# Hymba-style trunk layer on 8 cores: the second half's normed x turned by transposing transfers in place of TensorE

## The diff under test

The steps `XT` and `XLD` of the output projection are gone. Each normed row tile of the second half is turned by a transposing transfer that SyncE issues from `xns[1][0]` straight into `XT[1]`; the load of a later row tile of x follows it on the same queue. `NORM t+1` waits on VectorE until the transfer of tile t has landed. The loads of `WQ0`, and with them all that GpSimd issues afterwards, wait until all eight transfers have landed; so does the load of the q bias. From the second tile on, the squares of x are written to the columns of `MIX` that belong to the first row tile, whose products are done, and no longer to `xns[1][0]`. The other lines order reuse of buffers.

```diff
@@ out_steps
-            out.append(("XT", t))
             if t < 8:
                 out.append(("NORM", t + 1))
-            if t < 6:
-                out.append(("XLD", t + 3))
@@ TensorE: q_tile
-                i = j - 1 if s == 0 else 8 + j
-                e.wait_ge(a_xt, i + 1)
-                e.wait_ge(v_xt, i + 1)
+                if s == 0:
+                    e.wait_ge(a_xt, j)
+                    e.wait_ge(v_xt, j)
+                else:
+                    e.wait_ge(l_xt, 16 * j)
@@ TensorE: out_projection
-                    elif st[0] == "XT":
-                        i = 8 + st[1]
-                        e.wait_ge(v_xn, i + 1)
-                        bs = [next_bank("xa", i, a_xt, i + 1), next_bank("xb", i, v_xt, i + 1)]
-                        xt_tile(xns[1][0], bs, i)
@@ ScalarE: sum_squares
-                if s == 1:
-                    e.wait_ge(m_xt, 2 * i)
...
-                e.activation(out=junk if s == 0 else xns[1][0], in_=xs[s][slot], func=AF.Square,
-                             accum_out=sm[:, 0:1]).then_inc(a_ss, 1)
+                if i <= 9:
+                    e.activation(out=junk if s == 0 else xns[1][0], in_=xs[s][slot], func=AF.Square,
+                                 accum_out=sm[:, 0:1]).then_inc(a_ss, 1)
+                else:
+                    e.activation(out=MIX[:, :, 0:128], in_=xs[s][slot].rearrange("p (k n) -> p k n", n=128), func=AF.Square,
+                                 accum_out=sm[:, 0:1]).then_inc(a_ss, 1)
@@ ScalarE and VectorE: out_projection
-                    elif st[0] == "XT":
-                        xt_copy(1, st[1], 8 + st[1])
@@ VectorE: x_norm
+                if i > 9:
+                    e.wait_ge(l_xt, 16 * (i - 9))
@@ VectorE: y_bias
+                if s == 0 and b == 2:
+                    e.wait_ge(v_xn, 17)
@@ GpSimd: out_projection
                     elif st[0] == "WQ0":
                         e.wait_ge(m_y, 32 * s + at_y)
+                        e.wait_ge(l_xt, 128)
                         for h in range(2):
                             load(mk(O_WB + h * 8192, [16, 256], BF16), w_in, 256 * h, l_wq[h], 256)
@@ SyncE: out_projection
-                    if st[0] == "XLD":
+                    if st[0] == "NORM":
                         t = st[1]
-                        e.wait_ge(v_xn, 8 + t - 3 + 1)
-                        x_load(8 + t, t)
+                        e.wait_ge(v_xn, 8 + t + 1)
+                        e.dma_start(out=XT[1][:, :, (t - 1) * 128:t * 128], in_=xns[1][0], transpose=True).then_inc(l_xt, 16)
+                        if t < 6:
+                            x_load(8 + t + 3, t + 3)
                     elif st[0] == "BQ":
-                        e.wait_ge(m_xt, 34)
+                        e.wait_ge(l_xt, 128)
```

More of the change, by code:

```diff
@@ L289, in build_program @@
         l_scr = [sem("l_scr%d" % i) for i in range(2)]
-        l_rs, l_cp = sem("l_rs"), sem("l_cp")
+        l_rs, l_cp, l_xt = sem("l_rs"), sem("l_cp"), sem("l_xt")
         l_out = [sem("l_out%d" % i) for i in range(3)]
@@ L360, in kv_tile @@
                         e.wait_ge(l_kvw[0], 16 * (s + 1))
+                    if s == 0 and k == 0:
                         e.wait_ge(a_xt, i + 1)
-                    if k == 8:
-                        if s == 0:
-                            e.wait_ge(l_kvw[1], 16)
+                    if s == 0 and k == 8:
+                        e.wait_ge(l_kvw[1], 16)
                         e.wait_ge(v_xt, i + 1)
```

## The computation

```python
h = rms_norm(x, pre_norm_g)                    # (16384, 2048)
p = h @ w_in + b_in                            # 2048 -> 5376 columns
q, k, v, g_attn, glu_val, glu_gate, g_conv = split(p)
q, k = partial_rope(q), partial_rope(k)
attn = sliding_window_attention(q, k, v, sinks) * silu(g_attn)      # window 128
conv = conformer_conv(glu_val, glu_gate, ...) * silu(g_conv)        # depthwise 31, LayerNorm, pointwise
y = concat([attn, conv]) @ w_out + b_out       # 2048 -> 2048
x = x + rms_norm(y, post_norm_g)
```

## The kernel as it stood

| What | Value |
|---|---|
| Time, median of 3 runs | 1052.13 us |
| The profiled execution, its own time | 1051.74 us |
| Its span on the slowest core (core 5) | 1050.2 us |
| PE, DVE, ACT, POOL busy, share of the span | 96%, 51%, 37%, 20% |
| DMA engines busy, 440 to 523 us, the two main queues | 39.1% and 29.4% |
| Transposing transfers of 128x1024, issue to landing, least/median/most | 3.1/7.4/16.6 us |
| The two loads of the next q weights (523 to 552 us), issue to landing, median | 13.1 us |

### Its profile

How to read it: one execution, slowest core, us unless ns; L and a number is a source line. 1 busy time by engine, 2 the same in 40 slices (tenths; PEclk the granted TensorE clock), 3 DMA queues, 4 the chain that set the end, 5 groups by cost and what they waited for, 6 DMA issues and landing times.

```text
span 1050.2 us, 17881 instructions; the slowest of 8 cores (1035.7 to 1050.2 us)
## 1 busy us (share of the span) xinstructions
PE 1005.3 (96%) x6682; PEld 532.7 (51%) x6682; DVE 534.3 (51%) x921; ACT 383.8 (37%) x999; POOL 214.1 (20%) x216
## 2 busy tenths in 40 slices
PE   5899999999899999999999999999999999999996
PEld 3785445555455444444444744456566544444443
DVE  5475203567658294257545640045787729433334
ACT  4441113554545352055311212255655635302112
POOL 1170000344436300000000000013464440000000
PEclk9899999999989999999999999999999999999999
DMA  9977544699998989977599413368889976983444
GB/s 229 267 128 126 100 81 81 147 185 179 160 211 165 205 164 161 229 183 193 96 144 186 81 20 71 72 145 156 216 186 202 211 169 140 188 170 61 81 70 111
DMA packets 68405, 156.73 MB, mean 149 GB/s; under 512 B 45681, under 2 KB 46065, under 8 KB 57969
## 3 DMA queue, kind: packets, MB, share of 16 engines
q0 software_dynamic: 8928, 80.74, 45.0%
q1 hardware_dynamic: 59394, 74.85, 28.6%
HBM read 188.99 MB, written 36.83 MB: 215 GB/s over the span
## 4 chain that ended last, share of the span: by engine, by line
PE 81%; DMA 9%; DVE 4%; ACT 2%; issue 1%; SPq 1%; POOL 1%; DVEq 0%; ACTq 0%; POOLq 0%
PE psum L663 17%; PE psum L582 11%; PE psum L494 11%; PE psum L511 9%; PE psum L516 9%; PE psum L387 5%; PE psum L528 5%; DMA arena<-x_ext 4%; PE psum L634 3%; DMA arena<-w_out 3%; PE psum L366 2%; PE psum L447 2%; PE psum L384 2%; PE psum L562 1%; DMA arena<-scr 1%; PE psum L545 1%
## 5 line engine op out<-in xcount | busy, mean ns | idle before, releaser
L663 PE MATMUL psum<-arena 128*128 128x512 bf16 x1024 | 222.6, 379 | 0.0
L663 PEld LDWEIGHTS psum<-arena 128*128 128x128 bf16 x1024 | 99.9, 98 | 118.9
L511 PE MATMUL psum<-arena 128*128 128x352 bf16 (+1 forms) x768 | 122.7, 314 | 0.0
L516 PE MATMUL psum<-arena 128*128 128x352 bf16 (+1 forms) x768 | 120.7, 310 | 0.0
L582 PE MATMUL psum<-arena 128*128 128x512 bf16 x512 | 111.5, 379 | 0.0
L494 PE MATMUL psum<-arena 128*128 128x512 bf16 x512 | 111.0, 379 | 0.0
L782 ACT ACTIVATE arena<-psum,arena 128x128 f32<-128x128 f32 x256 | 91.1, 380 | 29.2 <-DVE arena L1063 29.2
L511 PEld LDWEIGHTS psum<-arena 128*128 128x128 bf16 x768 | 73.1, 99 | 42.4 <-issue 6.7
L1055 DVE COPY_PREDICATED psum<-arena,psum 128x1024 f32<-128x1024 uint16 x32 | 38.7, 1209 | 109.8 <-PE psum L545 109.8
L516 PEld LDWEIGHTS psum<-arena 128*128 128x128 bf16 x768 | 75.1, 98 | 37.8
L1181 DVE TENSOR_TENSOR arena<-psum,arena 128x512 f32<-128x512 f32 x64 | 43.5, 688 | 82.9 <-PE psum L663 71.7
(11 more groups left out here) (132 smaller groups left out, 1217.7 us busy)
## 6 DMA issues: line engine op xcount, KB each, us to landing
arena<-w_in POOLq DMA_DIRECT2D x12, 2048.0 KB, 16.0
arena<-x_ext SPq DMA_DIRECT2D x18, 1024.0 KB, 11.7
arena<-w_in POOLq DMA_DIRECT2D x15, 1024.0 KB, 9.9
out<-arena POOLq DMA_DIRECT2D x15, 1024.0 KB, 8.6
arena<-w_out POOLq DMA_DIRECT2D x6, 2048.0 KB, 21.5
scr<-arena SPq DMA_DIRECT2D x16, 264.0 KB, 3.9
arena<-scr SPq DMA_DIRECT2D x16, 264.0 KB, 3.8
arena<-scr SPq DMA_DIRECT2D x16, 263.8 KB, 4.8
```

Source lines behind the costliest of these rows:

```text
L511: mm = e.matmul(out=bank[bv][:, 0:n], lhsT=wbuf[:, k, o:o + 128], rhs=XT[s][:, k, st:st + n], start=(k == 0), stop=(k == 15))
L516: mm = e.matmul(out=bank[bg][:, 0:n], lhsT=wbuf[:, k, o + 128:o + 256], rhs=XT[s][:, k, st:st + n], start=(k == 0), stop=(k == 15))
L663: mm = e.matmul(out=bank[b], lhsT=MIX[:, k, j * 128:(j + 1) * 128], rhs=rhs[:, k, :], start=(k == 0), stop=(k == 15))
```

## Expected

TensorE, busy 96% of the span, was taken as the bound: 12.0 us removed, some 14 us of waiting for q weights added, 2 us lost, plus some 2 us for k and v weights: 1056 us, between 1040 and 1082.

## Measured

New time over old: 1.0136, so slower.

| What | Before | After |
|---|---|---|
| Time, median of all runs | 1052.13 us (5 runs) | 1071.99 us (5 runs) |
| Ratio, disturbed runs left out | 1 | 1.0136, 95% interval 1.0097 to 1.0175 |
| Time of the profiled execution | 1051.74 us | 1061.37 us |
| Its span on the slowest core | 1050.2 us (core 5) | 1059.8 us (core 3) |
| Median of the eight cores' spans | 1042.0 us | 1054.3 us |

The kernel became slower by about 1.4%, some 14 us.

A forecast was written before the change was run, and what follows sets the result against it.

The forecast's parts named there:

- a wait for the q weights with a small loss on top: Before the first q tile: TensorE, done at 539, waits some 14 us; 2 us lost, some 2 more at k and v.
- What the change removes: Second half's output projection: 8.4 us of transposes and 3.6 us of waiting for the normed tile go, 12.0 us together.
- The chain of norms and transfers: Second half, one buffer: norm 2.35 us, transfer, waits 0.5 us make 11.4 us a tile; eighth lands at 541.5.
- the 8.5 estimated: Time in us of one 128x2048 transposing transfer among the stores and loads of this stage.
- The load of the first q weights: Issued after the eighth transfer at 541.5; takes 9.9 us, up to 13.1, so q tiles start near 553.
- The loss at the k and v weights: After the q tiles: k and v weights, last in the GpSimd queue, come late and cost some 2 us.

## Afterwards

### Why the prediction was right, and where its terms were wrong

**The main cause.** The loads of the q weights lost the lead that they had on the end of the output projection. Before, they were issued at 523.97 us and the products ended at 550.85, 26.9 us later; after, they were issued at 531.34 and the products ended at 539.2, 7.9 us later. The load took 17.6 us, about as long as before, and could hide 7.9 of them: TensorE stood idle for 9.8 us. The load of the k and v weights, last in the same queue, came late in turn, which cost another 8.5 us. Shown by its opposite: the old kernel with its TensorE transposes, in which only these loads were issued six products later, took 1073.14 us (ratio 1.0204, interval 1.0152 to 1.0255). In the median of the cores TensorE was idle for 9.8 us there, and the tiles on the first q weights with the wait behind them took 39.8 us; the changed kernel has 9.6 and 39.9, the kernel before 0 and 30.4.

**The forecast as a whole held.** It said that the transposes' time would come back as a wait for the q weights with a small loss on top: 1056 us, between 1040 and 1082, most likely within 2%. The ratio of 1.0136 puts the time near 1066 us. The likeliest figure was 10 us too low, and several of its terms were off in directions that partly cancel, which is luck.

**What the change removes, said to be 12.0 us: nearly right.** The output projection went from 120.9 to 110.7 us in the median of the cores, 10.2 us less. With the transposes simply left out, with no transfers in their place and that part of the work undone, the kernel took 1044.16 us, a gain of some 8 us and not 12, since TensorE then reaches the k and v weights up to 3.4 us before they land.

**The chain of norms and transfers, said to take 11.4 us a tile and to end at 541.5: forecast too slow.** The norms started 10.2 us apart ((521.04 - 449.90) / 7), the transfers took 7.9 us in the median against the 8.5 estimated, and the loads went out at 531.34. The mechanism was right: with a single buffer, norm and transfer alternate, and the q weights wait for the eighth transfer. Counted from the first product on its core, the loads were issued 102.8 us later in the changed kernel and 83.6 us later with the transfers left out, so the chain delays them by about 19 us. No run shows what the transfers would take without the traffic beside them, and a second buffer was not tried.

**The load of the first q weights, said to take 9.9 to 13.1 us: forecast too fast.** It took 17.6 us (531.34 to 548.98), but it was hardly slower than before. It is two loads, 13.1 us in the median before and 13.8 after, and TensorE needs the later one: both had landed 16.7 us after the first issue before, and 17.4 us after the change. The forecast took the median of the two where the later one ends the wait. That the second q weights now go out at once behind the first does not explain the 17.6 us: with them issued only after the k and v weights, the load took 15.1 to 23.1 us from core to core, against 14.8 to 18.3 in the changed kernel. The two errors, 10 us too late for the chain and 4 to 8 us too short for the load, cancel in part, and the first q tile started at 549.0 where 553 was forecast.

**The loss at the k and v weights, said to be "some 2 us": this is the step that failed.** It was 8.5 us of waiting, and the k and v tiles took 1.6 us more. The forecast kept the wait and gave it a size without a reason. The store of y that must land before these weights are loaded was issued closely behind both q loads and took 32.4 us; in the kernel before, where the q weights had a longer start, the stores took 17.6 us. With the second q weights issued after the k and v weights, and nothing else changed, the stores took 18.6 us, this wait was gone on all eight cores and the k and v tiles took 15.2 us again. The idle time before the first q tile stayed there, at 12.5 us in the median, so it is not shown that this order brings the time back (1052.15 and 1064.47 us).

**Left out of the forecast: what a wait costs beyond itself.** After 9.8 us of idle time the granted clock was 0.50 (1.2 GHz) between 549 and 551 us, where the kernel before had 1.00; the first 32 matmuls took 9.11 us, not 7.07. After the second wait the first k and v tile took 3.57 us, not 1.91.

**The other way out, issuing the loads earlier beside the transfers, is worse.** With the wait of the q weights on the transfers taken away, the kernel took 1100.69 us in its profiled run (ratio 1.0491, interval 1.0429 to 1.0552): the last transfer took 75.9 us instead of 7.3, and the q bias and the second half's first tiles waited for it. So the gate is the smaller of two evils. Of the two places tried for these loads neither is good: before the last transfer they hold it up, and behind it they are late.

### What to carry to other kernels

When work is taken off the engine that sets the time, what it meets next must come earlier by as much: write down for each following load how far ahead of its use it is issued, and take the gain off that lead before counting it. Here 11 us of shorter products and 8 us of later issue, both counted from the first product, turned a lead of 26.9 us into one of 7.9, against a load of 17.6 us. Where several loads make up one operand, count to the landing of the last of them and not to the median. Follow the whole queue behind a load that is moved, too: a store queued behind it, and a load that needs the store's buffer, brought the second half of the loss.

### What the runs showed of the hardware

- A transposing transfer of 128x2048 took 4.3 to 9.4 us in the kernel after, where the transfer engines were busy for 0.87 of the time between 480 and 524 us, and 75.9 us beside a backlog in GpSimd's queue. In 20 us of that (540 to 560) its queue and GpSimd's had 212 and 214 packets, but 0.05 and 2.64 MB.
- Issuing such a transfer held its issuing engine: the instruction on SyncE lasted 1.8 to 7.4 us in the kernel after, and 49.5 us beside the backlog. What followed in its program went out later: behind the one issued at 472.85, which lasted 7.36 us, the next load of x went out at 480.26.
- Why the first wait grew in the kernel with the second q weights last, from 9.6 to 12.5 us in the median, with 6.5 us on one core and 16.6 on another, is not explained by any run here.
